# Fused two-block transformer: mask folded into the rotated rows, retention values by token, guest pieces dealt anew

### What does this kernel compute?

```python
def mla_attention(...):              # branch C of the first block, 8 heads in 4 pairs
    q_rope = rope(q_rope, cos, sin)  # 32 rotated features a head, beside 64 others
    k_rope = rope(k_rope_raw[:, :, None, :], cos, sin)[:, :, 0, :]   # one for all heads
    s = (jnp.einsum('bqhd,bkhd->bhqk', qn, k_nope)
         + jnp.einsum('bqhr,bkr->bhqk', qr, k_rope)) * scale
    mask = key_chunk[None, :] <= q_chunk[:, None]      # chunks of 64 tokens
    s = jnp.where(mask[None, None], s, -jnp.inf)
    p = jax.nn.softmax(s, axis=-1)

def second_block(...):               # 2 layers
    for i in range(DEPTH_2):
        u = rms_norm(h, attn_norm_w[i])
        fq, fk, fv, f_logit, rq, rk, rv, rg = jnp.split(u @ w_in[i], SPLIT_POINTS, axis=-1)
        fox = forgetting_attention(fq, fk, fv, f_logit + forget_bias[i])   # 8 heads of 64
        ret = chunkwise_retention(rotary(rq), rotary(rk) * HEAD_DIM ** -0.5, rv, log_gamma)
        ret = silu(rg) * head_group_norm(ret)          # mean and variance over a head
        h = h + concat(fox, ret) @ w_out[i]
```

### Which lines change?

- **Chunk mask.** The mask product and `consts_r` are gone. Rotated query and key rows lie in `c_query` and `c_key` (in `wb`) with 32 rows of mask factors beside them, so that one product of 64 rows gives the rotated part and the mask. The mask rows come by eight transfers from SP, after it has waited for the recurrence outputs (`b_y`). DVE writes the rotated rows in groups of 32 (`joined`), partly within pairs 0 and 1. The probabilities of branch C move to `y_hi` and `y_lo`.
- **Third query tile.** Its six transposes are one group, head 0 into `po` and head 1 into `pt`, and ACT copies both at once.
- **Retention values.** They are computed by token with `value_tiles`, before the pairs, so no transposes are needed; their centring (`centred`) is done by DVE at `qt` 0 of each pair. The retention scores use five banks.
- **Guests.** A pair of the second block has three guest panels (query, key, gate), in shares 4, 5, 4, 6, 5. The other shares keep their sums.
- ACT waits for `soft_pv` before the decay loads only in layer 1.

```diff
@@ SP, weights of the second merge
-            load_groups(8, N_MB, 8)
+            for j in range(2):
+                load_of_group(0, j, N_MB, 8)
+            sp.wait_ge(S("b_y"), PAIRS)
+            for group in range(4):
+                rows, odd = slice(group * ROPE, (group + 1) * ROPE), 1 - group % 2
+                sp.dma_start(c_query[rows, odd:4:2, :], dram["c_masks_q"]).then_inc(S("c_masks"), 16)
+                sp.dma_start(c_key[rows, odd, :], dram["c_masks_k"]).then_inc(S("c_masks"), 16)
+            for j in range(2, 4):
+                load_of_group(0, j, N_MB, 8)
+            load_groups(7, N_MB + 4, 10)
@@ PE, softmax_pair
                 def both_transposes(qt):
 
                     pe.wait_ge(S("soft_tcopy", 1), unit0 + (2 * qt + 1))
+                    if qt == 2:
+                        pe.wait_ge(S("soft_ofree", 1), pair + 1)
                     for hh in range(2):
                         pe.wait_ge(S("soft_p"), unit0 + (2 * qt + hh + 1))
                         for kb in range(qt + 1):
-                            at = (2 * hh + kb) * P
-                            last = nc.tensor.transpose(pt[:, at:at + P], probs[:, hh, kb * P:(kb + 1) * P], c["ident"])
+                            bank, at = (pt, (2 * hh + kb) * P) if qt < 2 else ((po, pt)[hh], kb * P)
+                            last = nc.tensor.transpose(bank[:, at:at + P], probs[:, hh, kb * P:(kb + 1) * P], c["ident"])
...
-                    if qt in (1, 2):
+                    if 0 < qt < TT:
                         both_transposes(qt - 1)
-                    if qt == TT - 1:
-                        transposes(2 * qt - 2)
                     if qt == TT:
                         last_transposes()
                     if qt <= TT:
-                        dense(shares[qt][0])
-                    if qt == TT - 1:
-                        transposes(2 * qt - 1)
-                    if 0 < qt <= TT:
-                        dense(shares[qt][1])
+                        dense(shares[qt])
@@ PE, scores_c
                     for hh in range(2):
-                        at = HD * hh + ROPE * (p % 2)
-                        rows = slice(at, at + ROPE)
-                        nc.tensor.matmul(sc[:, hh, 0:kw], qcur[rows, p // 2, cut], kcur[rows, 0, 0:kw],
-                                         start=False, stop=False)
-                    add_mask(qt, 1)
+                        rows = slice(HD * hh, HD * hh + HD)
+                        nc.tensor.matmul(sc[:, hh, 0:kw], c_query[rows, p, cut], c_key[rows, p % 2, 0:kw],
+                                         start=False, stop=True).then_inc(S("soft_s"), 1)
...
-            SHARES8 = ((6,), (3, 4), (3, 4), (3, 3), (3, 3))
-            SHARES6 = ((4,), (2, 3), (2, 2), (3, 3), (3, 2))
+            SHARES8 = (6, 7, 7, 6, 6)
+            SHARES_F = (4, 5, 4, 6, 5)
+            SHARES6 = (4, 5, 4, 6, 5)
@@ PE, before and in the pairs of the second block
                 value_tiles(layer, N_BLOCK1 + O_F + 8, attn_in, attn_base)
+                value_tiles(layer, N_BLOCK1 + O_RV, attn_in, attn_base)
...
-                    softmax_pair(pair + 8, scores_f(p), guest_panels(layer + p * 4 + (N_BLOCK1 + O_R), O_R, attn_in, attn_base),
-                                 SHARES8, acc_free, layer + (N_BLOCK1 + O_F + 12 + 4))
+                    softmax_pair(pair + 8, scores_f(p), guest_panels(layer + p * 3 + (N_BLOCK1 + O_R), p * 3 + O_R, attn_in, attn_base),
+                                 SHARES_F, acc_free, layer + (N_BLOCK1 + O_F + 12 + 4))
@@ PE, retention
-                        pe.wait_ge(S("r_sfree", 4), pair * 8 + 2 * jt + 2)
+                        pe.wait_ge(S("r_sfree", 5), pair * 8 + 2 * jt + 2)
...
-                values_r(0)
                 scores_r(0, (0, 1))
@@ DVE, rotated rows of branch C
+            def joined(dst, a, b, odd, signal):
+
+                for group in (odd, odd + 2):
+                    rows = slice(group * ROPE, (group + 1) * ROPE)
+                    last = v.tensor_tensor(dst[rows], a[rows], b[rows], ALU.add)
+                last.then_inc(S(signal), 1)
...
+                    if p == 0 and qt == 0:
+                        joined(c_key[:, 1, :], key, turned_key, 1, "c_kr")
+                    if p == 0 and qt in (1, 2):
+                        joined(c_query[:, qt, :], qcur[:, qt - 1, :], probs_t[:, qt - 1, :], qt % 2, "c_qr")
+                    if p == 1 and qt == 1:
+                        joined(c_query[:, 3, :], qcur[:, 1, :], probs_t[:, 1, :], 1, "c_qr")
@@ DVE, pairs of the second block
+                def centred(t):
+
+                    heads = values_r[l][:, t, :].rearrange("p (h f) -> p h f", f=HD)
+                    v.tensor_reduce(head_sums[:, :, 0], heads, AX.X, ALU.add, negate=True)
+                    dve.drain()
+                    v.scalar_tensor_tensor(heads, head_sums[:, :, :].broadcast_to([P, HEADS, HD]), 1.0 / HD, heads,
+                                           ALU.mult, ALU.add)
+                    dve.drain().then_inc(S("r_centred"), 1)
...
+                        if qt == 0:
+                            centred(p)
                         if qt == 1:
                             projected(0)
                         if qt == 2:
                             projected(1)
                         if qt == 3:
                             turned(0)
-                            guest(n + 2, (O_R + 2) % 4, dst[2])
```

More of the change, by code:

```diff
@@ L183, in probs_of_queries @@
         tile = wide_probs[which]
-        heads = [[WIDE, 2]] if hh is None else []
-        return bass.AP(tile, (hh or 0) * WIDE + qt * P, [[2 * WIDE, P]] + heads + [[ROW, qt + 1], [1, P]])
+        pitch = 12 * T if which == 1 else WIDE
+        heads = [[pitch, 2]] if hh is None else []
+        return bass.AP(tile, (hh or 0) * pitch + qt * P, [[2 * pitch, P]] + heads + [[ROW, qt + 1], [1, P]])
     def attn_tiles(l):
@@ L523, in head_scores @@
                                      start=True, stop=True).then_inc(S("soft_s"), 1)
-            def add_mask(qt, which):
-                for hh in range(2):
-                    nc.tensor.matmul(sc[:, hh, qt * P:(qt + 1) * P], consts_r[:, 0, :], consts_r[:, which, :],
-                                     start=False, stop=True).then_inc(S("soft_s"), 1)
             def scores_a(p):
@@ L998, in _ @@
             act.wait_ge(S("const_loaded"), 32)
-            nc.scalar.copy(consts_r[:, 0, :], c["ident"]).then_inc(S("mask_rounded"), 1)
-            nc.scalar.copy(consts_r[:, 1, :], c["mask"]).then_inc(S("mask_rounded"), 1)
             in_place(ACT.Exp, "b_lb", "b_lbexp", 0, lower)
@@ L1221, in _ @@
                 load_sums(0)
+                for j in range(4):
+                    high(half, full, N_BLOCK1 + O_RV + LOOK + j)
                 def pair_f(p):
@@ L1236, in weights @@
                     def weights(qt):
-                        if qt < 4:
-                            high(half + p * 2, full + p * 4, N_BLOCK1 + O_R + LOOK + qt)
+                        if qt < 3:
+                            high(half, full, p * 3 + (N_BLOCK1 + O_R + LOOK) + qt)
                     softmax_pair(pair + 8, 2 + l, weights, gates_r, -1.0)
@@ L1438, in guest, with factor_columns @@
                     dve.nop().then_inc(S(signal), 1)
-            def value_tiles(layer, first, i):
+            def factor_columns(i):
                 dve.wait_ge(S("col_t"), i + 1)
@@ L1444, in value_tiles @@
                 dve.drain()
+            def value_tiles(layer, first, group, dst):
                 for t in range(TT):
                     if t < TT - 1:
-                        dve.wait_ge(S("v_tile"), i * 3 + t + 1)
+                        dve.wait_ge(S("v_tile"), group * 3 + t + 1)
                     else:
                         dve.wait_ge(gemm_done, panel_done(layer + (first + 3)))
-                    v.tensor_scalar(wv[:, t, :], acc[:, (first + t) % 4, :], rstd_cols[:, t, :], None,
+                    v.tensor_scalar(dst[:, t, :], acc[:, (first + t) % 4, :], rstd_cols[:, t, :], None,
                                     ALU.mult).then_inc(acc_free, 1)
@@ L2172, in constant_arrays @@
                        2 * P // ROPE)[:, None]
-    return {"consts": consts, "consts2": consts2, "masks": masks, "rotary": rotary, "decay": decay}, inv_freq
+    tile, chunk = np.arange(T) // P, np.arange(T) % P // CHUNK
+    rows = [(t, n) for t in range(TT) for n in range(1, P // CHUNK)]
+    masks_q, masks_k = np.zeros((ROPE, T), np.float32), np.zeros((ROPE, T), np.float32)
+    for r, (t, n) in enumerate(rows):
+        masks_q[r] = (tile == t) & (chunk < n)
+        masks_k[r] = np.where((tile == t) & (chunk == n), MASKED, 0.0)
+    masks_q = np.stack([masks_q, masks_q], 1)
+    return {"c_masks_q": masks_q, "c_masks_k": masks_k, "consts": consts, "consts2": consts2, "masks": masks, "rotary": rotary, "decay": decay}, inv_freq
 def columns(a, rows=P):
```

111 lines of the change are left out of this document (45 added, 66 removed).

### What did one profiled run look like?

The page is one execution under the profiler, slowest core; times in us unless marked ns, Lnnn a source line. Parts: engine busy times, 40 slices in busy tenths (PEclk is TensorE's granted clock), DMA queues, the critical chain, the costliest instruction groups (busy, mean ns, idle before and its releaser), DMA issues.

```text
span 2313.1 us, 34132 instructions
## 1 busy us (share of the span) xinstructions
PE 2287.2 (99%) x11062; PEld 1817.0 (79%) x11062; DVE 1089.6 (47%) x1867; ACT 858.2 (37%) x1313; POOL 1181.7 (51%) x1554
## 2 busy tenths in 40 slices
PE   8999999999999999999999999999999999999997
PEld 6777876678888888877678888888777788888886
DVE  5468865444412314536755243354356755242444
ACT  5354454454322224323343222245333343232254
POOL 5446653345555455644355556556534256555563
PEclk9999999999999999999999999999999999999999
DMA  4221122123323222333223323223332232323232
GB/s 170 85 91 51 56 64 70 59 83 126 100 91 109 88 93 100 103 128 106 95 73 100 109 91 100 89 83 110 101 129 91 83 97 97 106 91 109 80 93 82
DMA packets 66855, 218.85 MB, mean 95 GB/s; under 512 B 8240, under 2 KB 8624, under 8 KB 66752
## 3 DMA queue, kind: packets, MB, share of 16 engines
q1 hardware_dynamic: 57888, 196.87, 25.9%
q10 hardware_dynamic: 8864, 20.62, 2.8%
HBM read 211.14 MB, written 2.13 MB: 92 GB/s over the span
## 4 chain that ended last, share of the span: by engine, by line
issue 43%; POOL 39%; PE 13%; DVE 2%; POOLq 1%; ACT 1%; DMA 1%; DVEq 0%; ACTq 0%; SPq 0%
POOL w_lo L2068 38%; PE acc L321 4%; PE acc L323 3%; PE acc L322 3%; POOLq L2115 1%; PE po L657 0%; PE sc L522 0%; PE po L473 0%; PE sc L657 0%; POOLq L2064 0%; DMA x<-in_x 0%; DMA raw<-in_w_ple_gate 0%; POOLq L2076 0%; DVE x_queries L1641 0%; DVE cums L1609 0%
## 5 line engine op out<-in xcount | busy, mean ns | idle before, releaser
L2068 POOL TENSOR_TENSOR w_lo<-raw,w_hi 128x256 fp32r<-128x256 f32 x1486 | 1133.5, 796 | 1063.9 <-ACT w_hi L859 1060.7
L321 PE MATMUL acc<-act_hi,w_hi 128*128 128x512 f32 x1696 | 673.4, 397 | 9.3 <-DVE act_lo L1401 8.2
L323 PE MATMUL acc<-act_hi,w_lo 128*128 128x512 f32 x1696 | 661.9, 390 | 0.0
L322 PE MATMUL acc<-act_lo,w_hi 128*128 128x512 f32 x1696 | 661.2, 390 | 0.0
L859 ACT CAST w_hi<-raw 128x1024 fp32r<-128x1024 f32 (+1 forms) x388 | 390.7, 1017 | 407.3 <-PE acc L323 221.0
L321 PE MATMUL acc<-y_hi,w_hi 128*128 128x512 f32 x1068 | 421.7, 395 | 0.0
L323 PE MATMUL acc<-y_hi,w_lo 128*128 128x512 f32 x1068 | 416.1, 390 | 0.0
L322 PE MATMUL acc<-y_lo,w_hi 128*128 128x512 f32 x1068 | 415.8, 389 | 0.0
L321 PEld LDWEIGHTS acc<-act_hi,w_hi 128*128 128x128 f32 x1696 | 319.1, 188 | 79.8 <-issue 9.8
L323 PEld LDWEIGHTS acc<-act_hi,w_lo 128*128 128x128 f32 x1696 | 318.9, 188 | 67.6
L322 PEld LDWEIGHTS acc<-act_lo,w_hi 128*128 128x128 f32 x1696 | 319.4, 188 | 65.4 <-issue 1.9
(11 more groups left out here) (347 smaller groups left out, 2145.9 us busy)
## 6 DMA issues: line engine op xcount, KB each, us to landing
raw<-in_w_ffn_wide SPq DMA_DIRECT2D x120, 512.0 KB, 3.3
raw<-in_w_in SPq DMA_DIRECT2D x102, 512.0 KB, 3.3
raw<-in_w_rest SPq DMA_DIRECT2D x72, 512.0 KB, 3.3
raw<-in_w_gate SPq DMA_DIRECT2D x24, 512.0 KB, 3.3
raw<-in_w_ple_gate SPq DMA_DIRECT2D x16, 512.0 KB, 3.2
raw<-in_w_branch SPq DMA_DIRECT2D x24, 256.0 KB, 2.6
raw<-in_w_ffn_narrow SPq DMA_DIRECT2D x16, 384.0 KB, 3.0
swap<-wab ACTq DMA_DIRECT2D x64, 64.0 KB, 2.0
```

Of the source, the lines that this page charges most:

```text
L321: nc.tensor.matmul(dst, w[0], src[0], start=start, stop=False)
L322: nc.tensor.matmul(dst, w[0], src[1], start=False, stop=False)
L323: return nc.tensor.matmul(dst, w[1], src[0], start=False, stop=stop)
L2068: last = nc.gpsimd.tensor_tensor(w_lo[:, slot, cut], raw[:, slot % 2, cut], w_hi[:, slot, cut], ALU.subtract)
```

### What were the times without the change?

| | us |
|---|---|
| median of 3 runs | 2314.75 (2314.58 to 2315.06) |
| the profiled execution | 2314.9 |
| its span, first to last instruction | 2313.1 |
| PE busy | 2287.2 (99%) |
| PEld busy | 1817.0 (79%) |
| POOL busy | 1181.7 (51%) |
| DVE busy | 1089.6 (47%) |
| ACT busy | 858.2 (37%) |

### What happened to the run time?

The edit cost 1.1% of the run time.

The changed kernel took 2340.45 us (median, 2338.9 to 2342.8) against 2314.9 for the kernel before, both measured on the same chip: a ratio of 1.011, with a 95% interval of 1.0097 to 1.0123. The forecast was 2334.5 with a range of 2321 to 2345. The profiled execution took 2340.1 us, of which the span is 2338.3, so 25.2 us more than before.

A forecast was written before the change was run, and what follows sets the result against it. The prediction took TensorE's instruction stream as the bound, with other engines and transfers hidden. It summed 30.3 us added and 10.6 removed to +19.7, so 2334.5 us, 0.85% slower, with a range of 2321 to 2345.

The forecast's parts named there:

- The last tile: Last query tile of all 8 second-block pairs: TensorE waits 2.2 us behind VectorE's key-panel evacuation, +17.6 us; S: scores' start.
- The first tile: In 6 of 8 second-block pairs, fewer guests uncover VectorE's normalisation: 1.7 us each, +10.2 us; Z: the pair's first scores' start.
- Centring: VectorE's centring at tile 0 of each pair: just hidden by five guests, 0.2 us in 6 pairs, +1.2 us.
- The clock: Rival: clock falls in the new gaps, the next guests (4 us) taking twice as long 14 times: 2390 us; chance 0.05.
- The mask product: Chunk attention of the first block: 16 mask products of 0.27 us leave TensorE, -4.3 us.
- The wider contraction costs nothing: Chunk scores: the rotated product over 64 rows takes no longer than over 32 (0.84 against 0.85 us).
- the joined panels: VectorE writes rotated rows by halves; two extra operations before the first chunk scores: +0.4 us (0 to 1.4).
- Retention: Eight value transpose groups leave TensorE (-4.7), waits before the retention scores go (-1.6), a bank wait comes (+0.9 us).
- The five-bank wait: The next retention pair's first scores want the bank of the previous pair's fifth: 0.15 us, 6 times, +0.9 us.
- One group for the third tile: Same six transposes in one group instead of two: 0, between 0 and -1.6 us (0.1 us for 16 pairs).
- matmuls 0.43 us apart behind the gaps: Sign listed as showing the forecast wrong: matmul spacing of the 1.2 GHz level, against 0.24 us at 2.4 GHz.
- both waits hidden: Rival: first-tile and last-tile waits both covered, the removed work standing almost alone: 2305.5 us; chance 0.07.

The follow-up runs named there:

- experiment 1: Changed kernel with the guests of a pair dealt 6, 5, 5, 4, 4 instead of 4, 5, 4, 6, 5: 2307.98 us.
- 2: Changed kernel with VectorE evacuating the key panel behind the last tile's normalising instead of behind the third tile's: 2314.53 us.
- experiment 5: Changed kernel with shares 6, 5, 4, 5, 4, fifteen pieces ahead of the last tile's scores: 2318.88 us.
- Experiment 8: Changed kernel with shares 5, 6, 5, 4, 4, sixteen pieces ahead of the last tile's scores: 2311.24 us.
- experiment 7: Changed kernel with VectorE evacuating the previous pair's gate panel behind the first tile's normalising, not ahead of its row maxima: 2341.91 us.
- Experiment 4: Changed kernel with two unused products of 512 columns put ahead of the last tile's transposes, where TensorE waits: 2329.89 us.
- experiment 10: Kernel before with the chunk mask product left out (scores lack the mask) and the 32-row products kept: 2311.29 us.
- experiment 9: Kernel before plus the chunk mask part of the change alone, one 64-row product per chunk score: 2310.83 us.

### Why was the prediction right, and by how much each step was off?

**The last tile** (17.6 us, measured 17.4 in waits, 18.7 by whole pairs). The count of pieces (13 ahead, 16 wanted), DVE's order and the sum of its chain were right: the mask addition at S + 4.75 came at S + 4.96, the second head's end at S + 8.5 near S + 8.55. Experiments 1, 2 and 5 show it from three sides: pieces moved ahead, the evacuation moved back, one piece short.

**The first tile** (10.2, measured 9.8 lost, but 8.0 against the kernel before). Guests were to go on at Z + 5.88 and did at Z + 5.85. The prediction counted the whole loss as new. It noted 0.3 us of it in the kernel before, among the rivals, and did not take it off. Experiment 8 gives the price of a guest there. What the prediction called a chain is better told as a full list, since experiment 7 took 0.8 us out of the chain and gained nothing.

**Centring** (1.2, measured 0 where it was forecast): the third scores show no wait. It does bound the kernel as soon as something is put beside it, as experiment 7 shows; "just hidden" was right.

**The clock** was the step that failed. It stood among the rivals with a chance of 0.05 and a price of 14 x 4 us, and was taken for all or nothing. The truth lies between: the level fell behind waits of 1.9 us in five of eight pairs of the profiled execution, for 1.5 to 1.6 us each, and never behind first-tile waits of 1.03 + 0.38. That is 7.8 us which the forecast leaves out, and the largest of its errors. Experiment 4 shows that these 7.8 us belong to the idle gap. The rule of the Trainium skill, "TensorE: Matmul & The Clock Gate", Part 1, that an idle engine drops to half its rate, holds here in direction. The Trainium skill ties the drop there to how long the engine has been idle, so it doesn't say, as the prediction did, that every one of these gaps brings it; priced so, it would have given 2390. For the start of the kernel the prediction read the level from the pace of the matmuls, 0.43 us; the profile's granted clock reads 1.00 there.

**The mask product** (-4.3). It is worth 0.25 in the tile shown in experiment 10, near the 0.27, and 0.2 on average over the stage (3.2 us). "The wider contraction costs nothing" compared the 32-row product with the 64-row one *ahead* of it, and both steps contained a change to or from 32 rows; without it, each is 0.1 us shorter. The chunk stage gave 6.9 instead of 4.3, and the joined panels cost 1.2 (1.3 in experiment 9) instead of 0.4.

**Retention** (-4.7 - 1.6 + 0.9 = -5.4, measured -4.9). The five-bank wait was 0.29, not 0.15. The values by token were not tried alone; this rests on the two traces.

**One group for the third tile** (0, between 0 and -1.6). From experiment 9's two groups, 381.66 to 381.96 and 384.13 to 384.38, to the changed kernel's one, 379.91 to 380.54, the six transposes went from 0.55 to 0.63 us, and the 18 guests around them from 4.34 to 4.21: next to nothing. What it does save is on VectorE's chain, 0.36 us in the last transposes of three chunk pairs, 1.1 us. It wasn't tried alone, so this rests on two traces.

The sign, the two large waits and their places were right. Two signs that the prediction had listed as "wrong" did appear: matmuls 0.43 us apart behind the gaps, and a retention stage that waits for VectorE (0.3 us, six times). In spans the forecast was +19.7 and the result +25.2, 5.5 more. Measured less forecast: clock +7.8, last tile +1.1, joined panels +0.8, retention +0.5, unassigned +1.3; against them chunk stage -2.6, first tile -2.2, centring -1.2. That the errors of +11.5 and -6.0 cancelled to 5.5 is luck. The rival "both waits hidden" (2305.5, from the point where 16 pieces stand ahead) was the right account of another deal: experiment 1 meets its condition and took 2308.0.

### What carries over to other kernels?

Where an in-order engine evacuates an accumulator between two steps of a softmax, count the pieces that stand ahead of it in TensorE's order: below that count every unit waits, at it the wait is gone, and a different deal of the same work (here 6, 5, 5, 4, 4, worth 32.5 us) can be worth more than the change it came with. Before moving a step out of a chain that is late, add up the engine's list to the next point where another engine waits, and look at what the other queues (here ScalarE's transfers) have standing behind the same panel. Price idle gaps of about 2 us in a dense TensorE stream above their length (here eight gaps of 1.88 us cost 7.8 us more, about 1 us each).

### What did the runs show of the hardware?

- Behind gaps of 1.9 us, with TensorE busy before and after, matmuls of 512 columns started 0.43 us apart instead of 0.23 (from 1074.17 to 1077.63 in the pair shown), in five of eight pairs. Behind gaps of 1.2 us (experiment 5, eight of them) the granted clock of both attention stages stayed at 1.00. The loss was 3.1 us in layer 0 (two pairs) and 4.7 in layer 1 (three). In experiment 7 it was six of eight pairs, 9.4 us. Behind the wait of 1.80 us at the kernel's end the last product was slow in three of twelve executions, for 0.9 us. What decides between the cases no run shows.
- Two products that compute nothing, 1.7 us of work in such a gap, made the kernel 10.6 us faster.
- For tiles of 384 keys, a 32-row product between a 64-row one and 128-row transposes cost TensorE 0.1 us on entering and 0.1 us on leaving, against one of 64 rows.
- A VectorE addition of 512 numbers a row took 0.67 to 1.17 us on 32 rows (changed kernel) and 0.69 or 1.17 on 128 (kernel before): splitting it by rows made no part cheaper. Why the same operation takes one or the other no run shows.
